# Block two: the projection tiles of fourier mixing and gating, and the spatial mixing, at other places in the mixer's order

## The diff under test

The second key-value tile moves behind the squares of the queries and keys, the first fg tile behind the head norms, and the second behind the rotation. The gate's sums and its scaling, which were parts of the step "knorm", become steps of their own ("gsum" ahead of the fourier product, "gmul" between the first two scores), with one more load of ScalarE's exponential table written out. The fourier product comes after the duplication of the keys, and the spatial mixing ahead of the loop. The early output products start one turn sooner, and the last pair of them is split over two turns.

```diff
-         ((0, 2), (1, 2))]
+         ((0, 2),), ((1, 2),)]
 ...
-    order = [("norm", 0)] + [("lin", (n, i)) for n in ("q", "kuv") for i in range(2)]
-    order += [("squares", 0), ("lin", ("fg", 0)), ("lin", ("fg", 1)), ("qnorm", 0), ("knorm", 0)]
-    order += [("rot", 0)] * rotary + [("fourier", 0), ("kdup", 0), ("scores", 0), ("scores", 1), ("soft", 0), ("mix", 0)]
+    order = [("norm", 0)] + [("lin", (n, i)) for n, i in (("q", 0), ("q", 1), ("kuv", 0))]
+    order += [("squares", 0), ("lin", ("kuv", 1)), ("qnorm", 0), ("knorm", 0), ("lin", ("fg", 0))]
+    order += [("rot", 0)] * rotary + [("lin", ("fg", 1)), ("kdup", 0), ("gsum", 0), ("fourier", 0), ("scores", 0), ("gmul", 0),
+                                      ("scores", 1), ("soft", 0), ("mix", 0), ("spatial", 0)]
     for i in range(8):
 
-        order += [("turn", i)] + [("soft", i + 1)] * (i < 7) + [("early", i - 1) if i else ("spatial", 0)]
+        order += [("turn", i)] + [("soft", i + 1)] * (i < 7) + [("early", i)]
         order += [("scores", i + 2)] * (i < 6) + [("values", i)]
     return order + [("out", i) for i in range(4)] + [("sum", 0)]
 ...
@@ ScalarE
                     root(sq[:, 4, :], banks[:, 0, 0:T], 1.0 / HD, free).then_inc(rstds.handle, 1)
-                    if c.sec != "kv":
-                        e_.wait_ge(*g_sums.at(c, 1))
-                        activate(cols[:, 0, 0:8], cols[:, 0, 0:8], ACT.Ln, scale=1.0 / HD, bias=EPS)
-                        e_.drain()
-                        activate(cols[:, 0, 0:8], cols[:, 0, 0:8], ACT.Exp, scale=-0.5).then_inc(rstds.handle, 1)
+                elif step == "gsum":
+                    e_.preload_act_table_set(EXP_LN)
+                    e_.wait_ge(*g_sums.at(c, 1))
+                    activate(cols[:, 0, 0:8], cols[:, 0, 0:8], ACT.Ln, scale=1.0 / HD, bias=EPS)
+                    e_.drain()
+                    activate(cols[:, 0, 0:8], cols[:, 0, 0:8], ACT.Exp, scale=-0.5).then_inc(rstds.handle, 1)
 ...
@@ VectorE, the part of "knorm" ahead of the scaling of q becomes
+                elif step == "gsum":
+                    for t in range(TT):
+                        ve.wait_ge(*taken(c, unit(c, "fg", 0, t)[0]))
+                    ve.tensor_tensor(hT[:, 0:2, :], g_nat, g_nat, ALU.mult)
+                    ve.drain()
+                    ve.tensor_reduce(cols[:, 0, 0:8].rearrange("p (t h) -> p t h", t=TT),
+                                     hT[:, 0:2, :].rearrange("p t (h d) -> p t h d", h=4), AX_X, ALU.add
+                                     ).then_inc(g_sums.handle, 1)
@@ VectorE, the part of "knorm" behind the scaling of k becomes
+                elif step == "gmul":
+                    ve.wait_ge(*rstds.at(c, 3))
+                    heads = g_nat.rearrange("p t (h d) -> p t h d", h=4)
+                    ve.tensor_tensor(heads, heads, cols[:, 0, 0:8].rearrange("p (t h) -> p t h", t=TT
+                                     ).unsqueeze(3).to_broadcast([P, TT, 4, HD]), ALU.mult).then_inc(g_made.handle, 1)
```

More of the change, by code:

```diff
@@ L200 @@
             "rot": 2}
-NO_SPOT = ("lin", "gate", "br", "out", "conv", "squares", "soft", "rows", "norm", "final", "early")
+NO_SPOT = ("lin", "gate", "br", "out", "conv", "squares", "soft", "rows", "norm", "final", "early", "gsum", "gmul")
 def spots(order):
@@ L1280, in two @@
                          "early": early}[step](c, i)
-                    elif step not in ("norm", "final", "squares", "soft"):
+                    elif step not in ("norm", "final", "squares", "soft", "gsum", "gmul"):
                         rest_two(c, step)
@@ L2129, in rest_two @@
                     if c.sec != "kv":
[L2131 to L2137, removed]
                         ve.wait_ge(*rstds.at(c, 1))
```

## What the kernel has to compute

```python
def layer(x, ctx, ...):            # block two, 256 tokens each of x and ctx, width 1024
    px = modulate(rms_norm(x, g1), sh1, sc1) @ w_in
    pc = modulate(rms_norm(ctx, g1), csh1, csc1) @ w_in
    qx, kx, vx, fx, ux, gvx = split(px)    # 512, 128, 128, 256, 256, 256 columns
    ...                                    # q, k: rms_norm per head of 64, axial rotation for x
    k_all, v_all = concat([kc, kx]), concat([vc, vx])
    mix_x = concat([latent_attention(qx, k_all, v_all),     # 8 query heads, 2 key-value heads
                    fourier_mix(fx),                        # fft2 over tokens and 64 channels, real part
                    chunk_spatial_gate(ux, gvx, v_g, w_s, b_s)]) @ w_out
    x = x + gt1 * mix_x
    x = x + gt2 * squared_relu_mlp(modulate(rms_norm(x, g2), sh2, sc2), w1, w2)
    ...                                    # ctx the same way, without rotation, in the first layer only

def chunk_spatial_gate(u, v, v_g, w_s, b_s):
    u, vh = gelu(u), gelu(v)               # v in chunks of 128 tokens, 4 heads of 64
    vh = rms_norm(vh, v_g)                 # per head
    return u * (einsum('hpq,bcqhd->bcphd', w_s, vh) + b_s)
```

## Where the time went without the edit

| what | value |
|---|---|
| median of 3 runs | 2831.52 us (2831.47 to 2831.56) |
| profiled execution | 2834.45 us, span 2832.7 us, granted clock 0.979 |
| TensorE matmul busy | 2706.1 us (96% of the span) |
| VectorE busy | 1383.9 us (49%) |
| ScalarE busy | 556.7 us (20%) |
| chain that ended last | PE 91%, DVE 3%, ACT 3%, issue 2% |

### One profiled run, no edit

One profiled execution on the slowest core, in us unless ns is written; L12 is line 12 of the kernel. 1 busy time (PEld: TensorE's weight loads), 2 busy tenths in 40 slices (PEclk: granted clock), 3 DMA queues, 4 the chain that ended last, 5 costly groups with the idle time before them and its releaser, 6 DMA issues.

```text
span 2832.7 us, 48634 instructions
## 1 busy us (share of the span) xinstructions
PE 2706.1 (96%) x19874; PEld 2427.0 (86%) x19874; DVE 1383.9 (49%) x2245; ACT 556.7 (20%) x1163; POOL 8.5 (0%) x19
## 2 busy tenths in 40 slices
PE   7999999999999999999999999899997899989999
PEld 6998768988998999876988899768996599966999
DVE  5554254324555555225521555436662466625665
ACT  2111132111111111123111111232113321123211
POOL 0000000000000000000000000000000000000000
PEclk9999999999999999998999999999998999999999
DMA  6654320234555556431124565423433144441342
GB/s 247 220 201 158 111 105 16 75 129 173 219 201 209 191 192 222 149 110 47 45 90 157 205 218 197 153 101 127 179 149 136 49 149 161 168 149 34 146 179 105
DMA packets 50169, 416.00 MB, mean 147 GB/s; under 512 B 4016, under 2 KB 4272, under 8 KB 29584
## 3 DMA queue, kind: packets, MB, share of 16 engines
q1 hardware_dynamic: 49344, 409.34, 39.2%
q0 software_dynamic: 592, 3.41, 0.3%
HBM read 411.69 MB, written 1.05 MB: 146 GB/s over the span
## 4 chain that ended last, share of the span: by engine, by line
PE 91%; DVE 3%; ACT 3%; issue 2%; DVEq 1%; ACTq 1%
PE units L734 29%; PE spots L734 22%; PE units L676 20%; PE spots L991 4%; PE units L1102 2%; PE spots L706 2%; PE units L1147 1%; PE units L1240 1%; PE units L805 1%; PE spots L715 1%; ACT squares L1308 1%; ACT probabilities L1308 1%; PE spots L1181 1%; PE units L1143 1%; PE spots L905 0%
## 5 line engine op out<-in xcount | busy, mean ns | idle before, releaser
L676 PE MATMUL units<-normed,weights 128*128 128x256 f32 x2016 | 453.9, 385 | 17.9 <-ACT normed L1308 14.9
L676 PEld LDWEIGHTS units<-normed,weights 128*128 128x128 f32 x2016 | 386.7, 193 | 80.5 <-issue 12.0
L734 PE MATMUL units<-normed,weights 128*128 128x128 f32 x2176 | 275.0, 280 | 21.7 <-DVE normed L1692 15.5
L734 PEld LDWEIGHTS units<-normed,weights 128*128 128x128 f32 x2176 | 259.7, 195 | 36.3 <-DVE normed L1692 17.4
L734 PE MATMUL spots<-normed,weights 128*128 128x128 f32 x2176 | 270.4, 278 | 0.0
L734 PEld LDWEIGHTS spots<-normed,weights 128*128 128x128 f32 x2176 | 259.6, 196 | 0.0
L1308 ACT ACTIVATE mla_q_rope<-units 128x256 f32<-128x256 f32 (+1 forms) x248 | 95.3, 387 | 591.8 <-PE units L734 554.3
L1807 DVE TENSOR_TENSOR delta_new_values<-spots,mla_q_rope 128x256 f32<-128x256 f32 x116 | 49.2, 424 | 277.9 <-PE spots L734 277.9
L734 PE MATMUL units<-hidden,weights 128*128 128x128 f32 x1472 | 180.9, 276 | 0.0
L734 PE MATMUL spots<-hidden,weights 128*128 128x128 f32 x1472 | 180.1, 275 | 0.0
L734 PEld LDWEIGHTS units<-hidden,weights 128*128 128x128 f32 x1472 | 172.0, 192 | 6.7 <-issue 6.7
(11 more groups left out here) (326 smaller groups left out, 3536.3 us busy)
## 6 DMA issues: line engine op xcount, KB each, us to landing
weights<-stream SPq DMA_DIRECT2D x140, 2048.0 KB, 7.7
values_mla_qk_mla_values<-stream SPq DMA_DIRECT2D x24, 2048.0 KB, 8.4
weights<-stream SPq DMA_DIRECT2D x46, 1024.0 KB, 5.2
weights<-stream SPq DMA_DIRECT2D x16, 768.0 KB, 5.6
constants<-consts SPq DMA_DIRECT2D x1, 1094.5 KB, 8.2
residual<-x_in SPq DMA_DIRECT2D x1, 1024.0 KB, 4.9
weights<-stream SPq DMA_DIRECT2D x4, 256.0 KB, 5.0
conv_in<-ctx_in POOLq DMA_DIRECT2D x1, 1024.0 KB, 5.1
```

The costliest lines, as they stand in the source:

```text
L676: mm = pe.matmul(dst, w[:, kt * width + col:kt * width + col + P], rhs[:, kt, :], start=(kt == 0), stop=(kt == k - 1))
L734: mm = pe.matmul(dst[:, m * P:m * P + P], weights[:, m, kt, :], moving(kt), start=(first and m == 0 and kt == 0), stop=(kt == n - 1), skip ...
```

## Measured

Run time stayed within half a per cent, down by 0.47%.

The kernel after took 2819.18 us (median of 5 runs, 2818.03 to 2819.99) beside 2831.56 us for the kernel before in the same runs (2831.47 to 2833.31): 12.4 us less. The ratio is 0.9953, 95% interval 0.994 to 0.9966, so the gain lies between about 10 and 17 us. The profiled executions differ by 14.5 us of span, 2.1 us more than the medians, as the profiled execution of the kernel before (2834.45 us) lies 2.9 us above its median and that of the kernel after (2819.99 us) 0.8 us.

A forecast was written before the change was run, and what follows sets the result against it. TensorE's instruction order and its waits for small ScalarE and VectorE results were taken to set the end in block two's mixer. 2831.5 - 11.9 (waits: 7.9 + 2.0 + 2.0) + 1.0 (loop loss) = 2820.6 us, between 2816 and 2826 us.

The forecast's parts named there:

- the 7.9 us of waits ahead of the rotation: Block two's mixer, two final passes: TensorE's wait for the head norms, expected back in full behind a 6.95 us tile.
- 2.0 us for the wait ahead of the key duplication: Two final passes: TensorE's wait for the rotated keys, expected back by placing a fourier-and-gating tile between rotation and duplication.
- 2.0 us for the wait of the first scores for the duplicated keys: Two final passes: this wait expected back by placing the fourier product between duplication and scores.
- a net loss of about 0.5 us a pass in the loop of attention: Gate multiplication in VectorE's chain and less cover for the last values, against spatial mixing filling a wait; 1.0 us in all.
- ScalarE's table switches: Two more a pass, 1.28 us each, expected to run while TensorE works on a 6.95 us tile.
- The rival in which ScalarE's order becomes the limit: Table loads, gate multiplication, shortened cover on the path: 5.1 us a pass, 15.4 us over three, 2835.0 us; no separate chance.
- the context pass, counted as unchanged: The pass without rotation, for which the prediction counted no gain or loss.

## Looking back

### Why the prediction came right, and where it did not

The main cause of the 12.4 us gained is the removed wait of TensorE ahead of the rotation in the two final passes, 3.94 us each, together with the low clock that followed it. With the first fourier-and-gating tile put back ahead of the head norms, and everything else as after, the kernel took 2833.1 us beside 2833.49 us for the kernel before on the same chip: all of the gain was gone.

The forecast was 2820.6 us and the measurement 2819.18 us, but that they lie so close is in part luck: 2.0 us counted for a wait that the change does not touch, and 4.5 us of TensorE's clock not counted, cancel in part.

- Right: the 7.9 us of waits ahead of the rotation. A tile of 6.95 us was to cover each wait of 3.94 us. After, the tile takes 6.87 us from its start to the rotation's, and the rotation follows it without a wait in both passes.
- Wrong: 2.0 us for the wait ahead of the key duplication. The profile's row of this wait had it one time, where there are two final passes. That wait belongs to the pass that makes only keys and values, at 2156.33 us before and 2156.41 us after, 2.04 us in both. In the final passes of the kernel before there was none.
- Not priced: TensorE's clock. Before, behind the idle 3.94 us, the rotation ran at a granted clock of 0.50, that is 1.2 GHz, and took 4.42 us; the fourier product behind it had 0.92. After, the rotation had 1.00, that is 2.4 GHz, and took 2.15 us. This is 2.27 us a pass, 4.5 us in all, and it more than replaces the missing 2.0 us. The Trainium skill, "TensorE: Matmul & The Clock Gate", Part 1, says that the gate grants one of two levels, full or half, by how busy the array has been; the trace agrees, with 0.50 and 1.00 for these same six records. That the idle gap was the cause was shown by four matmuls on constants put into the gap of the kernel before: with nothing else changed the rotation took 2.24 us, at 1.00.
- Right: 2.0 us for the wait of the first scores for the duplicated keys. The waits of 0.93 and 1.03 us are gone. With the fourier product put back ahead of the duplication, a wait of 1.16 us came back there and one of 0.93 us ahead of the fourier product, and the kernel took 2824.67 us.
- Right: a net loss of about 0.5 us a pass in the loop of attention. From the first scores to the second half of the output projection the last pass took 44.91 us before and 45.42 us after, the pass ahead of it 44.92 and 45.41 us. The wait ahead of the first transposition fell from 1.56 to 1.26 us, and the values of the last two turns, with less work ahead of them, wait 1.19 and 0.25 us where they waited 0.39 us and not at all. The gate's scaling between two maxima on VectorE costs 0.88 us rather than its own 0.69 us: with one tile and the scaling moved and the other steps of the loop in their old places, the first transposition started 6.34 us behind the first scores, and 5.47 us in the kernel before. The spatial mixing fills part of that: the wait was 2.42 us there, and 1.26 us after.
- Right: ScalarE's table switches cost nothing. There are six more, 1283 ns each, and no wait of TensorE stands behind them. The forecast put them beside a tile of 6.95 us; of the two added in the last pass one stands there (2527.12 us), the other beside the fourier product (2541.35 us). The Trainium skill, "ScalarE: Activation LUTs", section "What ACT_TABLE_LOAD costs", gives about 1283 ns for the load itself; the trace agrees, with 1283 ns. The rival in which ScalarE's order becomes the limit had no part in it.
- Missed, but small: the context pass, counted as unchanged. It has no rotation, but its waits ahead of the key duplication (0.43 us) and of the first scores (0.69 us) are gone after: 1.1 us.
- Open: the rest of that pass. In the profiled executions it was 2.7 us shorter after (311.28 against 313.99 us); 1.3 us of this is in the 112 records at its start (27.34 to 26.06 us), which the change does not touch. It also began 2.7 us later (1823.52 against 1820.79 us), in code that is the same. The four kernels of the experiments began it at 1820.93 to 1821.36 us, two of them with all of the kernel after but one step's place, so a later start that belongs to the change is not shown.

The parts do not add up one by one. One tile moved alone between the norms and the rotation gave 6.6 us (2826.9 us), not the 12.4 us of wait and clock. VectorE's part of the rotation, hidden before by the slow rotation and fourier product, came into sight with 0.83 us, and the wait of 1.03 us ahead of the scores stayed. The second tile and the fourier product behind it cover those two. Besides, the gate's scaling, which had to move with the tile, made the loop 0.88 us longer, and the context pass was 1.6 us longer. Nor is the clock alone worth its 4.5 us: with the matmuls on constants in the gap the kernel took 2831.68 us beside 2833.49 us, a ratio of 0.9996 (0.9986 to 1.0005), which cannot be told from no gain.

### What to carry to other kernels

Where an engine walks a fixed order through a chain of short dependent steps (norm, rotation, duplication, scores), put an independent piece longer than the wait into every link at once: covering one link shows the next, and here gave 6.6 us where all links together gave 12.4 us. Price a TensorE wait with the clock of the matmuls behind it, read from their start times, and not by the idle time alone. And before a wait is added to a sum, match its count and its start time with the passes that the change touches.

### What the hardware showed that was not expected

A wait of 3.94 us cost 6.2 us: 2.27 us more were paid by the six records behind it, at a granted clock of 0.50. Yet filling the gap with work that nobody needs did not pay: the rotation then ran at 1.00, but at the end of both final passes the granted clock was lower than before, 0.54 in place of 0.82 from the sums of squares to the first two groups of the feed-forward, and this stretch took 11.15 us in place of 9.4 us. What moved the low clock there is not known. Long runs of matmuls behind a wait vary too. The 112 records of the query and first key-value tiles took between 26.08 and 27.34 us in the three passes of the kernel before, and between 26.06 and 26.47 us after, with no change to them; a difference of a microsecond between two single profiles of such a stretch is no finding.
